# Expert weights loaded during the recurrence, the last store and first gather on a quiet queue, the last rows scaled on ScalarE

**Profiler page.** One profiled execution on the slowest core, in us unless ns is written; L12 is line 12 of the kernel. 1 busy time (PEld: TensorE's weight loads), 2 busy tenths in 40 slices (PEclk: granted clock), 3 DMA queues, 4 the chain that ended last, 5 costly groups with the idle time before them and its releaser, 6 DMA issues.

```text
span 479.0 us, 7992 instructions
## 1 busy us (share of the span) xinstructions
PE 453.8 (95%) x3145; PEld 309.1 (65%) x3145; DVE 258.9 (54%) x614; ACT 157.9 (33%) x357; POOL 80.6 (17%) x139
## 2 busy tenths in 40 slices
PE   5999899998999999999999998799999999999992
PEld 5889799775888678778888877633433333333271
DVE  3877813478668535687677377463321111123886
ACT  6765550356344644634323122111111111111131
POOL 4329300000000000010101104211055222200012
PEclk9999999999999999999999996699999999999998
DMA  8978410402200961061010269998999999998605
GB/s 300 232 283 308 153 32 1 175 1 81 97 2 0 220 177 30 0 194 51 0 45 1 68 199 417 324 367 286 421 358 406 407 425 417 423 406 328 246 0 197
DMA packets 32162, 96.73 MB, mean 202 GB/s; under 512 B 9027, under 2 KB 12235, under 8 KB 25409
## 3 DMA queue, kind: packets, MB, share of 16 engines
q1 hardware_dynamic: 28832, 87.54, 50.0%
q0 software_dynamic: 3296, 8.75, 5.5%
HBM read 84.18 MB, written 14.95 MB: 207 GB/s over the span
## 4 chain that ended last, share of the span: by engine, by line
PE 81%; DVE 8%; DMA 5%; ACT 3%; issue 1%; POOL 1%; SPq 0%; POOLq 0%; ACTq 0%; DVEq 0%
PE ps L2218 16%; PE ps L1861 8%; PE ps L1863 8%; PE ps L1862 8%; PE ps L2197 7%; DMA we_gu<-in_w_up 3%; PE ps L2077 3%; PE ps L2079 3%; PE ps L2078 3%; PE ps L2170 2%; PE ps L2102 2%; PE ps L2261 1%; DVE w_lo_q L1184 1%; PE ps L2262 1%; DVE w_lo L1187 1%; PE ps L1997 1%
## 5 line engine op out<-in xcount | busy, mean ns | idle before, releaser
L2218 PE MATMUL ps<-we_gu,xT 128*32 128x512 f32 x768 | 85.6, 597 | 1.5 <-ACT xT L1095 0.9
L2218 PEld LDWEIGHTS ps<-we_gu,xT 128*32 128x32 f32 x768 | 24.5, 110 | 53.9 <-issue 51.3
L1861 PE MATMUL ps<-hT_hi,w_hi 128*128 128x288 f32 (+2 forms) x160 | 48.7, 304 | 1.3 <-DVE w_lo_q L1184 0.8
L2197 PE MATMUL ps<-we_d,hhT 128*32 128x512 f32 x384 | 43.5, 592 | 0.6 <-DVE hhT L1783 0.6
L1861 PE MATMUL ps<-w_hi,hT_hi 128*128 128x512 f32 x96 | 38.9, 405 | 0.3 <-DVE w_lo L1187 0.3
L1862 PE MATMUL ps<-w_lo,hT_hi 128*128 128x512 f32 x96 | 37.5, 390 | 0.0
L714 POOL TENSOR_SCALAR ms<-osq 128x4 f32<-128x4 f32 (+1 forms) x5 | 1.0, 195 | 195.6 <-ACT logf L1013 195.6
L1861 PEld LDWEIGHTS ps<-hT_hi,w_hi 128*128 128x128 f32 x160 | 30.2, 189 | 4.9 <-issue 2.5
L2197 PEld LDWEIGHTS ps<-we_d,hhT 128*32 128x32 f32 x384 | 12.8, 110 | 28.5 <-issue 27.7
L1729 DVE TENSOR_TENSOR hh<-sg,ps 128x256 f32<-128x256 f32 x9 | 3.8, 421 | 48.9 <-ACT sg L1111 48.9
L911 ACT ACTIVATE w_hi<-ring,g_col 128x512 fp32r<-128x512 f32 (+1 forms) x48 | 28.7, 680 | 0.3 <-DMA ring<-in_w_in 0.3
(11 more groups left out here) (406 smaller groups left out, 992.0 us busy)
## 6 DMA issues: line engine op xcount, KB each, us to landing
we_gu<-in_w_gate SPq DMA_DIRECT2D x16, 1024.0 KB, 9.3
we_gu<-in_w_up SPq DMA_DIRECT2D x16, 1024.0 KB, 12.8
we_d<-in_w_down SPq DMA_DIRECT2D x16, 1024.0 KB, 11.8
ring<-in_w_in SPq DMA_DIRECT2D x4, 2048.0 KB, 7.8
y_pairs<-mask_made SPq DMA_DIRECT2D x1, 4608.0 KB, 13.5
pair<-y_pairs SPq DMA_DIRECT2D x4, 1024.0 KB, 8.1
ring<-in_w_in SPq DMA_DIRECT2D x3, 1024.0 KB, 8.5
x_first<-in_x_p SPq DMA_DIRECT2D x4, 512.0 KB, 10.0
```

The costliest lines, as they stand in the source:

```text
L1861: pe.matmul(out, stationary[0], moving[0], start=c == 0, stop=False)
L2197: last = pe.matmul(ps[cols, 4 + 2 * (b % 2) + half, :], hhT[:, f, cols], we_d[u][:, f, 512 * half:512 * half + 512], start=f == 0, stop=f ...
L2218: last = pe.matmul(ps[cols, 0, :], xT[:, c, cols], we_gu[u][:, :, c, :], start=c == 0, stop=c == KC - 1)
```

**Old kernel.**

| | before |
|---|---|
| time, median of 3 (lowest to highest) | 481.26 us (480.59 to 482.38) |
| the profiled execution: time, span | 480.78 us, 479.0 us |
| PE, DVE, ACT, POOL busy | 453.8, 258.9, 157.9, 80.6 us |
| chain that ended last | PE 81%, DVE 8%, DMA 5%, ACT 3% |

**Computes.**

```python
x = x + jnp.concatenate([att, rec], axis=-1) @ w_o
h = rmsnorm(x, norm2_g)
g_idx = jnp.argmax(h @ w_rg + b_rg, axis=-1)            # best of 4 groups
e_top, e_idx = lax.top_k(e_logits_of_that_group, 2)     # two of its 4 experts
gates = softmax(e_top) * p_group
for e in range(16):                                     # 1024 -> 256 -> 1024
    y = (jax.nn.silu(h @ w_gate[e]) * (h @ w_up[e])) @ w_down[e]
    out = out + gates[..., e:e + 1] * y
y_prompt, y_sample = rmsnorm(x + out, final_norm_g)
```

**Modification.**

- The weights of experts 0 and 1 get rooms of the recurrence's operands: `kf` and `logf` are interleaved by tile, so that expert 0's gate lies over tiles 0 and 1 and its up over tiles 2 and 3, and expert 1 lies over `vf` and `qf`. Their loads are issued between the h2 stores, each after `osq_ready` says that the tiles are done.
- The down blocks get separate rooms. Those of experts 0, 1 and 3 are issued before the first gather. Expert 3's gate and up and expert 2's down are issued after it has landed.
- The last tile's rows are scaled on ScalarE instead of VectorE, and ScalarE zeroes `xg` (a copy of the identity with scale 0) instead of a GpSimd memset.
- The total count of each expert goes to PSUM bank 3 instead of 6, the fillers to bank 0 instead of 3, and the last tile's slots wait for their own rank alone. `take_x(0)` goes ahead of the routing exponential on ScalarE.

```diff
-        kf = place("kf", [P, NT, BW])
-        logf = place("logf", [P, NT, BW])
+        kf_at = cursor[0]
+        kfl = place("kfl", [P, NT, 2, BW])
+        kf, logf = kfl[:, :, 0, :], kfl[:, :, 1, :]
         x_first_at = cursor[0]
+        vf_at = cursor[0]
         vf = place("vf", [P, NT, BW])
...
         oml = lb_bc[:, BW:2 * BW]
-        kf_flat = kf[:, :, :].rearrange("p t k -> p (t k)")
-        lb_t = kf_flat[:, 2 * BW:4 * BW]
+        lb_t = kfl[:, NT - 2, :, :].rearrange("p a k -> p (a k)")
         hT_flat = hT_f[:, :, :].rearrange("p k t -> p (k t)")
...
         iota_tok = place("iota_tok", [P, TOK])
+        last_hot = place("last_hot", [P, PER, TOK], F32R)
         assert cursor[0] <= end_attention
...
         over_block = place("over_block", [P, NT * 2, 2, OVER_UNITS], F32R)
-        last_hot = place("last_hot", [P, PER, TOK], F32R)
-        experts_at = after_weights - 2048
-        assert cursor[0] <= experts_at and OVER_UNITS <= NE
+        assert OVER_UNITS <= NE
...
         gu_bytes, d_bytes = 2 * KC * FE * 4, 2 * D * 4
-        gu_at = [experts_at + 2 * gu_bytes, experts_at + 3 * gu_bytes, raw_at, raw_at + gu_bytes]
-        assert raw_at + 2 * gu_bytes <= mix_at and experts_at + 4 * gu_bytes <= gg_at
+        d_at = [hT_at, hT_at - d_bytes, hT_at + d_bytes, hT_at + KC * TOK * 4]
+        gu_at = [kf_at, vf_at, raw_at, raw_at + gu_bytes]
+        assert cursor[0] <= d_at[1] and 2 * d_bytes <= KC * TOK * 4 and d_at[3] + d_bytes <= kf_at
+        assert raw_at + 2 * gu_bytes <= mix_at and gu_at[0] + gu_bytes <= kf_at + (NT - 1) * 4 * BW * 2
+        assert gu_at[1] + gu_bytes <= gg_at and gu_bytes // 2 == (NT - 1) * 4 * BW
         we_gu = [at(f"we_gu{i}", [P, 2, KC, FE], F32, gu_at[i]) for i in range(UNROLL)]
-        we_d = [at(f"we_d{i}", [P, 2, D], F32, experts_at + i * d_bytes) for i in range(UNROLL)]
-        assert UNROLL * d_bytes <= 2 * gu_bytes
-
-        pair_at = [gu_at[0], gu_at[0] + 8 * D, gu_at[1], gu_at[1] + 8 * D, experts_at]
-        assert 4 * d_bytes >= 8 * D and 2 * d_bytes <= gu_bytes
+        we_d = [at(f"we_d{i}", [P, 2, D], F32, d_at[i]) for i in range(UNROLL)]
+
+        pair_at = [gu_at[0], gu_at[0] + 8 * D, gu_at[1], gu_at[1] + 8 * D, d_at[0]]
+        assert d_bytes >= 8 * D and 2 * d_bytes <= gu_bytes
         pair = [at(f"pair{t}", [P, 2 * D], F32, pair_at[t]) for t in range(NT)]
...
         assert rows_of(NT - 1) == DEC and 2 * DEC == P
-        out_half = kf[0:DEC, 0, :]
+        out_half = kf[0:DEC, NT - 1, :]
...
-            return ps[:, 6, (t - NT + 1) * NE:(t - NT + 2) * NE] if t >= NT - 1 else ps[:, 4, t * NE:(t + 1) * NE]
+            if t == NT:
+                return ps[:, 3, 0:NE]
+            return ps[:, 6, 0:NE] if t == NT - 1 else ps[:, 4, t * NE:(t + 1) * NE]
...
-            for t in range(PROMPT_TILES - 1):
-                store_h2(t)
+            store_h2(0)
+            sp.wait_ge(osq_ready, 2)
+            expert(0, 0, 0, 1)
+            store_h2(1)
+            sp.wait_ge(osq_ready, NT - 1)
+            expert(0, 0, 1, 2)
+            expert(1, 1, 0, 1)
+            store_h2(2)
+            assert PROMPT_TILES == 4
...
             sp.wait_ge(k_stored, 32)
-            sp.wait_ge(rec_taken, NT)
-            expert(0, 0, 0, 2)
+            sp.wait_ge(osq_ready, NT)
+            expert(1, 1, 1, 2)
+            expert(0, 0, 2, 3)
             store_h2(PROMPT_TILES - 1)
...
                          St[0].rearrange("k (h v) -> k h v", h=BH)).then_inc(out_stored, 16)
-            expert(1, 1, 0, 2)
             sp.wait_ge(out_ready, 2 * NT)
             expert(2, 2, 0, 2)
+            expert(1, 1, 2, 3)
             store_h2(NT - 1)
-            expert(3, 3, 0, 2)
+            expert(3, 3, 2, 3)
...
             sp.wait_ge(gathered[0], 16)
-            for u in range(UNROLL):
-                expert(u, u, 2, 3)
+            expert(3, 3, 0, 2)
+            expert(2, 2, 2, 3)
             def group_weights(turn, g):
...
-            pool.wait_ge(out_ready, 2 * NT)
-            pool.memset(xg[:, :, :], 0.0).then_inc(xg_clear, 1)
-
-
             pool.wait_ge(h2_ready, NT + 1)
...
                 pool.dma_start(gf_bc[:, cols], io["gf"][cols].partition_broadcast(P)).then_inc(stored[b], 16)
-            pool.wait_ge(xg_clear, 1)
+            pool.wait_ge(xg_clear, PER)
             for t in range(NT):
...
                 pool.memset(xg[:, b, :], 0.0).then_inc(xg_clear, 1)
-                pool.wait_ge(xg_clear, PER * i - PER + b + 2)
+                pool.wait_ge(xg_clear, PER * i + b + 1)
                 pool.tensor_copy(now_tok[:, b, :], table_tok[:, bass.ds(s + PER, 1)]).then_inc(col_copied, 1)
...
             h2T_half(NT - 1)
+            act.wait_ge(rstd2_ready, NT)
+            act.activation(h2[0:DEC, 0, :], h2[0:DEC, 0, :], ACT.Copy, scale=stats[0:DEC, 4, NT - 1:NT]).then_inc(h2_ready, 1)
+            for b in range(PER):
+                act.activation(xg[:, b, :].rearrange("p (a k) -> p a k", k=P),
+                               ident[:, :].unsqueeze(1).to_broadcast([P, D // P, P]), ACT.Copy, scale=0.0).then_inc(
+                                   xg_clear, 1)
...
+            take_x(0)
             act.wait_ge(route_diff, 1)
             act.activation(rb[:, :, :], rb[:, :, :], ACT.Exp).then_inc(route_exp, 1)
-            take_x(0)
...
                 dve.tensor_tensor(h2[0:r, t % 2, :], x[0:r, t, :], g2_bc[0:r, :], ALU.mult).then_inc(h2_ready, 1)
-
-            def scale_rows(t):
-                r = rows_of(t)
-                dve.wait_ge(rstd2_ready, t + 1)
-                dve.wait_ge(h2_turned, t + 1)
-                dve.tensor_scalar(h2[0:r, t % 2, :], h2[0:r, t % 2, :], stats[0:r, 4, t:t + 1], None,
-                                  ALU.mult).then_inc(h2_ready, 1)
...
                 mine = scratch[0:r, 0:2 * NE].rearrange("p (i e) -> p i e", i=2)
-                dve.wait_ge(rank_ready, (NT - 2, NT - 1, NT + 1)[max(t - NT + 3, 0)])
+                dve.wait_ge(rank_ready, max(t + 1, NT - 2))
                 chain(dve.tensor_tensor(mine, picks[0:r, t, :, :],
...
             mark_blocks(NT - 2)
-            scale_rows(NT - 1)
+            dve.wait_ge(rstd2_ready, NT)
             take_logits(NT - 1)
...
             dve.tensor_copy(rank_v[:, 0:NT - 1, :], ps[:, 4, 0:(NT - 1) * NE].rearrange("p (t e) -> p t e", e=NE))
-            dve.tensor_copy(rank_v[:, NT - 1:NT + 1, :], ps[:, 6, 0:2 * NE].rearrange("p (t e) -> p t e", e=NE))
+            dve.tensor_copy(rank_v[:, NT - 1, :], rank_cols(NT - 1))
+            dve.tensor_copy(rank_v[:, NT, :], rank_cols(NT))
             top_g = scratch[:, 0:NT]
...
             for _ in range(30):
-                pe.matmul(ps[:, 3, 0:2 * P], decay_m[:, 0, :], decay_m[:, :, :], start=True, stop=True)
+                pe.matmul(ps[:, 0, 0:2 * P], decay_m[:, 0, :], decay_m[:, :, :], start=True, stop=True)
             pe.wait_ge(gathered[0], 16)
```

**Outcome.** The kernel now needs 0.97% less time.

The changed kernel takes 476.81 us (median of 5, 476.71 to 478.02) against 481.26 us: 4.45 us less, ratio 0.9903 with a 95% interval of 0.9884 to 0.9922. The profiled executions are 480.78 and 476.80 us, their spans 479.0 and 475.0 us.

What follows compares the result with a forecast made beforehand. TensorE waiting for the first gather was taken as the bound where the change acts, with the fillers the limit afterwards. 2.60 us idle + 0.88 + 0.69 from the clock = 4.2 us, giving 477.0 us, between 475.2 and 479.2.

Steps and rivals of the forecast that it cites:

- the store, and not the token table, held the first gather: Before the first gather: last h2 store, landing at 302.9 us, held it; token table part was ready by about 300.5.
- moving loads ahead would land it before 299 us: Last h2 store: little ahead of it, so it lands before 299 us and the gather goes out at about 300.6.
- the fillers, the matmuls that TensorE runs ahead of the first transposes, become the limit: After the routing: gather lands at 305.3 us, before the fillers end at 306.0; gain there is the 2.60 us idle.
- The term itself: TensorE before the first transposes: its 2.60 us idle goes, not the whole advance of the gather.
- The clock: First transposes 1.09 us instead of 1.97, first gate/up block 7.00 instead of 7.69, as without idle the clock holds.
- the later turns shift along: Expert phase: later turns start on loads that TensorE's own progress releases, so they move earlier too; no separate size.
- The prediction's strongest counter-case: Expert phase: nearly full DMA gives the gain back, about 481 us; no own chance, within 0.5% got 0.11.
- the early loads cost nothing: Early expert loads: they run where the DMA row is nearly empty, at no cost.
- The scaling on ScalarE: Last h2 rows: scaled about a microsecond earlier; taking it off VectorE adds at most a tenth, as logits wait for TensorE.
- The sum of 4.2 us: Whole gain: 2.60 us idle, 0.88 on the first transposes and 0.69 on the first gate/up block.

**Why the prediction held, and where it was off.**

It forecast 477.0 us, from 475.2 to 479.2; 476.81 us was measured.

- **The main cause: the last store had stood behind expert loads in its DMA queue.** The prediction said that the store, and not the token table, held the first gather, and that moving loads ahead would land it before 299 us. It landed at 298.4 instead of 302.9, and the gather went out at 301.11 instead of 303.96. With 3 MB more of expert loads put in front of that store, and all rooms, engines and early loads as after the change, the store took 13.74 us instead of 4.9, the first transposes started 8.1 us later (1.3 us of it because the store went out later), and the kernel took 486.60 us. On each DMA engine a queue's descriptors are consumed in ring order, says the Trainium skill, "DMA: Bandwidth & Descriptors", section "Queues, rings and completion order"; the landing times here agree: 3.0 us behind a nearly drained queue, 4.9 after the change (4.9 and 6.0 in two variants with the same loads in front), 8.2 before it, 13.74 behind the extra loads.
- **That the fillers, the matmuls that TensorE runs ahead of the first transposes, become the limit with 0.7 us to spare: off.** The prediction let the gather go at 300.6 us and land at 305.3, ahead of the fillers' end at 306.0. It went out at 301.11, as 0.8 us lay between the writing of its table part (about 300.3) and the issue, and the fillers ended at 305.65, just as its rows came. With 15 fillers instead of 30 TensorE was free at 303.3 us and still started at 305.41, against 305.62, so there the gather was the limit. With 30 fillers and the scaling back on VectorE the gather's rows were there by 305.39, while the fillers ran until 305.98. Which of the two ends last differs between these executions. The term itself held, since they come so close: 2.60 us of idle went, and the start moved by 2.99 us with fillers that began 0.15 us and ended 0.36 us earlier.
- **The clock: right in kind, a little large.** Forecast were 0.88 us on the first transposes and 0.69 on the first block, 1.57 together; 0.57 and 0.62 were won, as TensorE now waits 0.24 us for ScalarE's copy of the transposed rows, which a slower pair of transposes had hidden. The price of a half clock shows with half the fillers: a start 0.2 us earlier, the clock at 0.50, 1.39 us more for the first transposes and block, and 478.25 us for the kernel. That the granted clock follows how busy the array has lately been is also what the Trainium skill says, "TensorE: Matmul & The Clock Gate", section "What's actually happening"; the windows agree, with 0.51 behind the idle and 1.00 without it.
- **That the later turns shift along: right, but only because the bytes had been moved ahead.** The prediction's strongest counter-case was an expert phase paced by the DMA that would give the gain back. After the change TensorE's wait for loads in the last turn grew from 0.6 to 0.8 us. With the queue made quiet in the kernel before, by moving the loads of experts 2 and 3 behind the gather and none to an earlier stretch, 4 MB more came behind the gather, TensorE waited 6.5 us for weights, 5.8 of them in the second turn, and the kernel took 485.75 us, slower than before the change (about 1.2 us of it from a clock that fell earlier in the routing). So the early loads are not a second gain; they pay for the quiet queue. The expert phase itself won nothing: from the second transposes to the end it took 160.73 us before and 160.91 after.
- **That the early loads cost nothing: right.** TensorE was busy 36.76 of the 37 us from 250 to 287 in both, while the DMA went from 82 to 157 GB/s, and the fillers behind it all started at 299.71 and not at 299.86.
- **The scaling on ScalarE: right to count next to nothing, wrong about what makes the store earlier.** The prediction gave the scaling on ScalarE about a microsecond of an earlier store. With it back on VectorE the store was issued at 293.74 us, against 293.46 after the change and 294.70 before, so ScalarE gives 0.3 of the 1.2 us, and the kernel took 476.68 us. That VectorE got there a microsecond earlier than before the change because GpSimd's memset was gone is argued from the rows, not tested.

The sum of 4.2 us compares with 4.18 us at the second transposes, 4.0 us between the two spans and 4.45 us between the medians. That it agrees so closely is luck: the start moved 0.39 us more than the idle alone, as the fillers also ended 0.36 us earlier, which the prediction did not count, and the clock gave 0.38 us less. The other parts of the change (the zeroing, the PSUM banks, the shorter waits) were not tested one by one; by these rows they have no more room than those 0.36 us.

**What to carry to other kernels.**

A small store that a later gather depends on should find its queue drained: look up how many bytes were issued in front of it and what it took to land, before looking at the engines. Where the next stage is paced by its loads, bytes taken from in front of the store belong in an earlier stretch with idle DMA, not behind the dependent transfer: there they cost 5.8 us of waiting here. And an idle stretch ahead of a TensorE stage can cost more than its length: here 2.60 us, and 1.19 us more behind it at the lower clock.

**What the runs showed of the hardware that was not expected.**

- The landing time of the 256 KB store grew faster than the bytes in front of it. With 3 MB issued from 286.5 us it took 4.9 us, and 6.0 in one variant. With 6 MB issued from 287 us, which at about 420 GB/s would be through by 302 (an estimate), it took 13.74 us and landed at 308.5, as the DMA share fell to zero; from 300 to 306 us the engines moved only 281 to 401 GB/s. The 0.5 MB of gain rows that GpSimd's queue loaded from 295 us on landed by about 306, too. Which of the queues held it, no run here separates.
- The gather gained little from a quiet queue. From its issue to its rows took 4.65 us before, where the DMA share was 0.98 in the first 2 us of it, and 4.2 to 4.5 us after the change and in the variants, where it was 0.00 to 0.53.
- With many loads outstanding, the issue of a 1 MB load itself could take long on SyncE: up to 2.6 us each in the kernel before with 4 MB of loads moved behind the gather, once 8 MB had been issued from 306.6 us on, against 0.3 to 0.8 us for most loads elsewhere. The six loads issued within 3 us ahead of the late store took at most 0.72 us each; what sets it, no run here separates. From the timeline of the former:

```profile
319.89 2.54 SPq L605 DMA_DIRECT2D we_gu<-in_w_gate  x1
322.53 2.57 SPq L605 DMA_DIRECT2D we_gu<-in_w_up  x1
```
